# Earlier loads of the first values and queries, later loads of w_o and of the late latent queries

## The edit

The first pair's values get a place of their own in the buffer that held the tokens (x): blocks 0 to 11 are loaded at the beginning of the last key group, blocks 12 to 15 before the store of job LATE + 6. The first two heads' queries get a buffer that lies over h_f and are loaded before the store of job LATE + 1 (before: LATE + 4). The mask goes through another buffer and is loaded after the keys of the first two heads. Pair 1 is loaded without waiting for the last job. Of the latent queries two heads are loaded in the stick-breaking stage as before, and six at the start of the latent stage; the first half of w_o (2 MB) is loaded in the latent stage, after the values of its third pair.

```diff
-def load_pair_values(eng, W, R, L, pair):
+def load_pair_values(eng, W, R, pair, blocks=slice(0, TILES)):
...
+def values_arrived(pair):
+
+    return 16 * (pair // VALUE_RING + 1 + (pair % VALUE_RING == 0))
...
-        mask_raw = x[:, 0, 0:TG + 3 * P]
+        mask_raw = A["raw"][:, 0, 0:TG + 3 * P]
...
                 sp.wait_ge(turned, turn(g, KD))
+                if g == NG - 1:
+                    for i in range(2):
+                        sp.wait_ge(vals_stored[i], 16 * (g * 4))
+                    load_pair_values(sp, W, R, 0, slice(0, 4 * g))
...
                 if g == NG - 1:
-                    sp.dma_start(mask_raw, T["sb_mask"]).then_inc(mask_loaded, 16)
                     for i in range(2):
                         sp.wait_ge(keys_stored[i], 16 * (g * 4 + 2))
-                    for h in range(KEY_RING):
+                    for h in range(2):
+                        load_head_keys(sp, W, R, h)
+                    sp.wait_ge(ada_used, ADA)
+                    sp.dma_start(mask_raw, T["sb_mask"]).then_inc(mask_loaded, 16)
+                    for h in range(2, KEY_RING):
                         load_head_keys(sp, W, R, h)
...
-                    if g == NG - 1 and j == LATE + 4:
-                        load_queries(sp, W, R, slice(0, 2), R["first_q_loaded"])
+                    if g == NG - 1 and j == LATE + 1:
+                        sp.wait_ge(turn_low, read(g, READS))
+                        load_queries(sp, W, R["first_q"], slice(0, 2), R["first_q_loaded"])
+                    if g == NG - 1 and j == LATE + 6:
+                        for i in range(2):
+                            sp.wait_ge(vals_stored[i], FIRST_VALUES[i])
+                        load_pair_values(sp, W, R, 0, slice(4 * g, TILES))
...
-            for i in range(2):
-                sp.wait_ge(K["vals_stored"][i], K["first_values"][i])
-            load_values(0)
-            load_queries(sp, W, R, slice(2, HEADS), R["q_loaded"])
+            load_queries(sp, W, sq[:, 2:HEADS, :], slice(2, HEADS), R["q_loaded"])
+            load_values(1)
             sp.wait_ge(K["job_done"], K["jobs"])
-            load_values(1)
...
-            for half in range(2):
-                sp.dma_start(L["mq"][half * HD:(half + 1) * HD, :, :].bitcast(F32), W["q"][HEADS:2 * HEADS].rearrange("h p t -> p h t")).then_inc(l_loaded, 16)
+            load_queries(sp, W, L["mq"][:, 0:2, :], slice(HEADS, HEADS + 2), l_loaded)
             load_values(3)
...
             load_values(4)
-            for i in range(2):
-                sp.dma_start(F["down_raw"][:, i, :, :], output_rows(T, i)).then_inc(wo_loaded, 16)
...
             for h in (2, 3):
                 sp.wait_ge(S["z_done"], S["heads_scored"][HEADS - 4 + h])
                 load_keys(h)
+            load_queries(sp, W, mq[:, 2:HEADS, :], slice(HEADS + 2, 2 * HEADS), mq_loaded)
             sp.wait_ge(S["pv_done"], S["units"])
             load_values(1)
...
                 load_values(pair)
+                if pair == 2:
+                    for i in range(2):
+                        sp.dma_start(F["down_raw"][:, i, :, :], output_rows(T, i)).then_inc(wo_loaded, 16)
+            sp.wait_ge(wo_loaded, 32)
...
+                    if k == 2:
+                        pe.wait_ge(mq_loaded, 32)
```

More of the change, by code:

```diff
@@ L543, in load_head_keys, with load_queries @@
     eng.dma_start(head_keys(R, h).bitcast(F32), W["k"][h]).then_inc(R["k_loaded"][h % KEY_RING], 16)
-def load_pair_values(eng, W, R, L, pair):
+def load_pair_values(eng, W, R, pair, blocks=slice(0, TILES)):
     side, at = pair // 4, pair % 4
-    source = W["v"][side][:, at * 2 * P:(at + 1) * 2 * P].rearrange("(b p) n -> p b n", p=P)
-    eng.dma_start(L["vpair"][:, pair % VALUE_RING, :, :].bitcast(F32), source).then_inc(R["v_loaded"][pair % VALUE_RING], 16)
-def load_queries(eng, W, R, heads, loaded):
+    source = W["v"][side][:, at * 2 * P:(at + 1) * 2 * P].rearrange("(b p) n -> p b n", p=P)[:, blocks, :]
+    eng.dma_start(R["vpair"][pair % VALUE_RING][:, blocks, :].bitcast(F32), source).then_inc(R["v_loaded"][pair % VALUE_RING], 16)
+def values_arrived(pair):
+    return 16 * (pair // VALUE_RING + 1 + (pair % VALUE_RING == 0))
+def load_queries(eng, W, to, heads, loaded):
     for half in range(2):
-        eng.dma_start(R["hq"][half * HD:(half + 1) * HD, heads, :].bitcast(F32), W["q"][heads].rearrange("h p t -> p h t")).then_inc(loaded, 16)
+        eng.dma_start(to[half * HD:(half + 1) * HD, :, :].bitcast(F32), W["q"][heads].rearrange("h p t -> p h t")).then_inc(loaded, 16)
 def phase_keys(nc, T, W, R, A, r, shared):
@@ L683, in low_of @@
             return h_l[:, k, :] if k < KD else lat_l[:, k - KD, :]
+        last_value = value_slot(NG - 1, SBV + 3)
+        FIRST_VALUES = [16 * sum(v % 2 == i for v in range(last_value + 1)) for i in range(2)]
         @block.sync
@@ L1055, in _ @@
                     mm.then_inc(job_done, 1)
-        last_value = value_slot(NG - 1, SBV + 3)
         return {
@@ L1061, in phase_keys @@
             "keys_stored": keys_stored, "vals_stored": vals_stored, "rot_stored": rot_stored, "stores": 16 * NG * 4, "rot_stores": 16 * NG,
-            "first_values": [16 * sum(v % 2 == i for v in range(last_value + 1)) for i in range(2)],
         }
@@ L1108, in phase_stick_breaking @@
         y_low_made, y_sum_made, y_made = s.sem("y_low_made"), s.sem("y_sum_made"), s.sem("y_made")
-        wo_loaded, tables_made = s.sem("wo_loaded"), s.sem("tables_made")
+        tables_made = s.sem("tables_made")
         block = s.block()
@@ L1135, in load_values @@
                     sp.wait_ge(pv_done, LAST_OF[2 * (pair - VALUE_RING) + 1] + 1)
-                load_pair_values(sp, W, R, L, pair)
-            for i in range(2):
-                sp.wait_ge(K["vals_stored"][i], K["first_values"][i])
-            load_values(0)
-            load_queries(sp, W, R, slice(2, HEADS), R["q_loaded"])
+                load_pair_values(sp, W, R, pair)
+            load_queries(sp, W, sq[:, 2:HEADS, :], slice(2, HEADS), R["q_loaded"])
+            load_values(1)
             sp.wait_ge(K["job_done"], K["jobs"])
-            load_values(1)
             for i in range(2):
@@ L1277, in scores @@
                 keys = head_keys(R, h)
+                queries = (R["first_q"] if h < 2 else sq)[:, h, :]
                 if kind == X:
                     for part in range(2):
-                        pe.matmul(out, sq[:, h, part * OWN:part * OWN + P], keys[:, TG:2 * TG], start=part == 0, stop=False, skip_group_check=True)
+                        pe.matmul(out, queries[:, part * OWN:part * OWN + P], keys[:, TG:2 * TG], start=part == 0, stop=False, skip_group_check=True)
                     for part in range(2):
                         at = part * OWN + P
-                        pe.matmul(out[0:HALF, :], sq[:, h, at:at + HALF], keys[:, 3 * TG:4 * TG], start=part == 0, stop=False, skip_group_check=True)
+                        pe.matmul(out[0:HALF, :], queries[:, at:at + HALF], keys[:, 3 * TG:4 * TG], start=part == 0, stop=False, skip_group_check=True)
                     masked(out, CROSS).then_inc(z_done, 1)
@@ L1288, in scores @@
                     at = part * OWN + tile * P
-                    mm = pe.matmul(out, sq[:, h, at:at + P], keys[:, j * TG:(j + 1) * TG], start=part == 0, stop=part == 1 and kind in (0, 1), skip_group_check=True)
+                    mm = pe.matmul(out, queries[:, at:at + P], keys[:, j * TG:(j + 1) * TG], start=part == 0, stop=part == 1 and kind in (0, 1), skip_group_check=True)
                 if kind == B:
@@ L1312, in values @@
                     at_least(pe, y_made, h - 1)
-                    pe.wait_ge(v_loaded[h // 2 % VALUE_RING], 16 * (h // 2 // VALUE_RING + 1))
+                    pe.wait_ge(v_loaded[h // 2 % VALUE_RING], values_arrived(h // 2))
                     if h == 0:
@@ L1318, in value @@
                 def value(block):
-                    return L["vpair"][:, h // 2 % VALUE_RING, block, (h % 2) * P:(h % 2 + 1) * P]
+                    return R["vpair"][h // 2 % VALUE_RING][:, block, (h % 2) * P:(h % 2 + 1) * P]
                 for b in range(4):
@@ L1350, in phase_stick_breaking @@
             "z_done": z_done, "pv_done": pv_done, "left_made": left_made, "low_made": low_made, "y_sum_made": y_sum_made, "y_made": y_made,
-            "l_loaded": l_loaded, "wo_loaded": wo_loaded, "tables_made": tables_made, "units": N, "heads_scored": [at + 1 for at in LAST_OF],
+            "l_loaded": l_loaded, "tables_made": tables_made, "units": N, "heads_scored": [at + 1 for at in LAST_OF],
         }
@@ L1363, in phase_latent_attention @@
     with Scope(nc, "m", r, shared) as s:
-        vpair = L["vpair"]
+        vpair = R["vpair"]
         mq, mq_r, krot = L["mq"], L["mq_r"], L["krot"]
@@ L1394, in phase_latent_attention @@
         own_loaded, xn_done = s.sem("own_loaded"), s.sem("xn_done")
+        mq_loaded, wo_loaded = s.sem("mq_loaded"), s.sem("wo_loaded")
```

(23 more changed lines are left out.)

## What the kernel has to compute

```python
z = jnp.einsum('bqhd,bkhd->bhqk', q_blk, k_pre).astype(jnp.float32) * (SB_HEAD_DIM ** -0.5)
log_keep = jnp.where(strict, jax.nn.log_sigmoid(-z), 0.0)
log_later = lax.cumsum(log_keep, axis=3, reverse=True) - log_keep
w = jnp.where(strict, jnp.exp(jax.nn.log_sigmoid(z) + log_later), 0.0)
return jnp.einsum('bhqk,bkhd->bqhd', w.astype(v_pre.dtype), v_pre)
...
mix = jnp.concatenate([sb_y, mla_y], axis=-1) @ w_o[l]
```

## Baseline

| | before |
|---|---|
| median of 3 runs | 856.8 us |
| the profiled execution's own time | 857.14 us |
| span of its slowest core (of 8, 837.2 to 855.6) | 855.6 us |
| PE busy | 727.3 us (85%) |
| DVE busy | 495.5 us (58%) |
| ACT busy | 355.5 us (42%) |
| POOL busy | 256.7 us (30%) |
| packets of the SyncE queue, share of 16 DMA engines | 65.1% |

### Profiler output for the unedited kernel

The page is one execution under the profiler, slowest core; times in us unless marked ns, Lnnn a source line. Parts: engine busy times, 40 slices in busy tenths (PEclk is TensorE's granted clock), DMA queues, the critical chain, the costliest instruction groups (busy, mean ns, idle before and its releaser), DMA issues. The chain is left out here.

```text
span 855.6 us, 12952 instructions; the slowest of 8 cores (837.2 to 855.6 us)
## 1 busy us (share of the span) xinstructions
PE 727.3 (85%) x4002; PEld 615.3 (72%) x4002; DVE 495.5 (58%) x771; ACT 355.5 (42%) x591; POOL 256.7 (30%) x193
## 2 busy tenths in 40 slices
PE   0857999999999999995688779997857989999992
PEld 0535878788788878874477658886746979999991
DVE  4473477847766783624689776775464463333326
ACT  3104543521342252123377345665543535555530
POOL 0003352310140131010445421354075673334420
PEclk9976999999999999997899898999987989999997
DMA  8995556876696681888969998530584545666401
GB/s 264 312 332 171 173 154 200 303 202 187 216 263 182 185 266 62 222 311 226 254 204 266 258 276 315 198 100 1 147 295 149 156 159 166 180 184 189 149 1 49
DMA packets 79154, 169.61 MB, mean 198 GB/s; under 512 B 4176, under 2 KB 44016, under 8 KB 75888
## 3 DMA queue, kind: packets, MB, share of 16 engines
q1 hardware_dynamic: 79088, 168.79, 65.1%
HBM read 129.71 MB, written 39.06 MB: 197 GB/s over the span
## 5 line engine op out<-in xcount | busy, mean ns | idle before, releaser
L1806 POOL TENSOR_TENSOR f_up_l<-f_up_raw,r_kv 128x2048 fp32r<-128x2048 f32 x16 | 75.9, 4746 | 108.8 <-ACT r_kv L1760 108.8
L1875 DVE TENSOR_TENSOR f_a_l<-f_act,f_a_h 128x256 fp32r<-128x256 f32 x32 | 29.5, 923 | 84.0 <-ACT f_a_h L1794 83.8
L107 PE MATMUL f_ps_u<-r_wk,r_kv 128*128 128x256 f32 x256 | 72.9, 285 | 0.1
L108 PE MATMUL f_ps_u<-r_wk,f_up_l 128*128 128x256 f32 x256 | 72.8, 284 | 0.0
L109 PE MATMUL f_ps_u<-r_wk,r_kv 128*128 128x256 f32 x256 | 72.7, 284 | 0.0
L1837 DVE TENSOR_TENSOR f_down_l<-r_down_raw,f_down_h 128x2048 fp32r<-128x2048 f32 x18 | 44.6, 2480 | 41.2 <-ACT f_down_h L1765 41.2
L107 PE MATMUL f_ps_d<-f_down_h,f_a_h 128*128 128x512 f32 x128 | 51.3, 401 | 4.6 <-DVE f_a_l L1875 4.6
L1765 ACT ACTIVATE f_down_h<-r_down_raw 128x2048 fp32r<-128x2048 f32 x20 | 38.1, 1911 | 33.9 <-PE f_ps_d L109 33.9
L107 PE MATMUL a_ps<-a_h_h,a_wk_h 128*128 128x512 f32 x128 | 49.9, 390 | 1.7 <-PEq L83 1.7
L108 PE MATMUL f_ps_d<-f_down_h,f_a_l 128*128 128x512 f32 x128 | 51.1, 399 | 0.0
L107 PEld LDWEIGHTS f_ps_u<-r_wk,r_kv 128*128 128x128 f32 x256 | 49.6, 194 | 1.6 <-issue 0.5
(11 more groups left out here) (330 smaller groups left out, 2029.3 us busy)
## 6 DMA issues: line engine op xcount, KB each, us to landing
a_raw<-ada_later SPq DMA_DIRECT2D x32, 512.0 KB, 5.0
v_scratch<-k_vals SPq DMA_DIRECT2D x32, 512.0 KB, 4.6
l_vpair<-v_scratch SPq DMA_DIRECT2D x8, 2048.0 KB, 14.3
f_up_raw<-w_up SPq DMA_DIRECT2D x16, 1024.0 KB, 7.0
r_down_raw<-w_down SPq DMA_DIRECT2D x16, 1024.0 KB, 6.1
k_scratch<-k_keys SPq DMA_DIRECT2D x28, 512.0 KB, 4.4
b_ada<-ada_first SPq DMA_DIRECT2D x8, 1024.0 KB, 16.5
a_x<-x SPq DMA_DIRECT2D x16, 512.0 KB, 9.1
```

The costliest lines, as they stand in the source:

```text
L107: pe.matmul(out, wh, xh, start=first, stop=False)
L108: pe.matmul(out, wl, xh, start=False, stop=False)
L1806: nc.gpsimd.tensor_tensor(up_l[:, i % SLOTS, :, :], up_raw[:, i % SLOTS, :, :], up_h[:, i % SLOTS, :, :].bitcast(F32), ALU.subtract).then_ ...
L1875: nc.vector.tensor_tensor(a_l[:, f % 3, :], act2[:, f % 2, :], a_h[:, f % 3, :].bitcast(F32), ALU.subtract).then_inc(al_made, 1)
```

## On the chip

The kernel now needs 0.96% less time.

The changed kernel takes 0.9904 of the time before, with a 95% interval of 0.9881 to 0.9928: of 858.08 us (the median of the kernel before, measured beside it) that is 8.2 us less. The median of all its 20 runs is 850.85 us.

The account below looks back on a forecast made before the run. Bound by a hand-over, then VectorE's chain: 2 to 3 us at the start plus waits of 3.65, 5.0 and 2.0 us made 11 to 13 on TensorE, perhaps 8 to 9 given back, 0.5 allowed for the latent stage: 848.5 us (842 to 855).

Parts of the forecast that it names:

- The wait for the first pair of values, 3.65 us: Start of the stick-breaking stage: the wait of 3.65 us at 418.96 should go.
- The 5.0 us wait for the fourth pair: Stick-breaking stage: TensorE's longer wait for a pair of values, 5.0 us, should go, with 1.5 MB less ahead of its transfer.
- The first queries' early load is worth 2 to 3 us at the start: After the last key group: TensorE's 9.0 us wait is worth about 4 us at most; 2 to 3 us counted.
- some ten jobs: Last key group: the first queries were to come some ten jobs sooner.
- A wait of 2.0 us for the later queries goes or shrinks: After the last key group: TensorE's 2.0 us standstill for the later queries should go or shrink.
- VectorE gives back part of 11 to 13 us, leaving 8 to 9: TensorE saves 11 to 13 us together; VectorE, 96% busy in a good stretch, gives back perhaps 8 to 9 us of it.
- The latent stage pays 0.5 us for the loads that it takes over: Latent stage: takes in 3.5 MB later, with the last keys behind w_o; 0.5 us allowed.
- The way to slower: End of key stage: ScalarE stalls behind mask and stores; late loads hold up latent heads: 861 us; slower had chance 0.07.

## Review

### Why the prediction was right, and the step that missed

The forecast was 848.5 us from 856.8, a gain of 8.3 us, with two waits for values as the core of it. Measured was a ratio of 0.9904 (0.9881 to 0.9928), 8.2 us of 858.08. The total was right; its parts were not all, and that it came out so close is partly luck: 2 to 3 us were counted for the first queries, which were worth nothing, and the first values were worth more than the 3.65 us counted for their wait.

**The main cause** is that two pairs of values no longer arrive late. The stretch from the last key tile before the value jobs to the latent stage's first product fell from 140.4 to 131.8 us (medians over the cores), and the two stages behind it changed by 0.5 us or less (the latent stage took 95.8 us before, the finish 254.9). The early loads (first values and first queries) are worth 4.5 us alone (140.4 to 135.9 with the late loads undone) and 5.8 us on top of the late loads (137.6 to 131.8). The late loads (six heads' latent queries and w_o moved to the latent stage) are worth 2.8 us alone and 4.1 us on top. Each path adds to the same 8.6 us. The two ways of counting a part differ by 1.3 us, and each number is from one execution, so the split is no sharper than that.

- *The wait for the first pair of values, 3.65 us, should go.* It went, and it was worth more than its length. With the first values' early load undone and all else changed, the wait was back with 1.7 to 5.0 us on every core, and the stretch was 139.7 us in place of 131.8. That run's size is not sharp: five of its eight cores have a median of 137.6, so 5.8 us. With the wait TensorE's granted clock in the 10 us from the first product with values was 0.66 to 0.83 on six of the eight cores, with the change 0.84 to 1.00 on all, so part of the loss can be the lower clock's; how much was not separated.
- *The 5.0 us wait for the fourth pair should go, since 1.5 MB less stands ahead of its transfer.* It went: on one core the pair's 2 MB landed 13.8 us after issue, where it took 21.8 before, and 22.2 with the late loads put back (9.6 to 13.8, 17.8 to 22.1 and 18.6 to 22.5 us over all cores). TensorE's wait came back with them on every core, 1.5 to 5.3 us. The late loads are worth 2.8 to 4.1 us, and 3.9 to 4.3 us counted from the first product with values. The Trainium skill, "DMA: Bandwidth & Descriptors", in "Queues, rings and completion order", says that each DMA engine takes up what SyncE queued on it in ring order; the trace agrees, as with 1.5 MB less issued ahead of it the pair landed 8.0 us sooner after its issue on that core. Of w_o nothing was separated by a run; it was issued after the fourth pair had arrived, so it can't have held that pair up.
- *The first queries' early load is worth 2 to 3 us at the start.* This is the step that missed. The 8.8 us wait (core 7) vanished and the first scan came 3.3 us sooner (47.2 to 43.9 us behind the last key tile), but the point where GpSimd and ScalarE need the last value stores landed came 1.8 us later (50.4 to 52.2), and the first split can't pass it. The last value store was issued 42.7 us behind the last key tile in place of 41.8, and GpSimd went on 9.6 us behind that issue in place of 8.9 (medians). With only the first queries put back to their old place the stretch was 130.7 us against 131.8: their early load is worth nothing that can be seen here. (The forecast also had these loads moved by some ten jobs; the program's order moves them by five.) The prediction had named that wait for the stores and had still counted a gain ahead of it.
- *A wait of 2.0 us for the later queries goes or shrinks.* On one core it fell from 1.1 us to none; over all cores from at most 2.0 us to at most 0.7.
- *VectorE gives back part of 11 to 13 us, leaving 8 to 9.* The size came out, for another reason: what was missing was the queries' share. Of the other waits nothing was given back that can be seen: on one core they were 9.1 us (8.0 for values, 1.1 for the later queries), and its stretch fell by 11.5 us (144.3 to 132.8). Behind the first values VectorE is indeed the limit now, busy 19.68 of 20 us late in the stage on one core (13.16 before), and the stretch from there to the latent stage is 74.7 to 75.8 us on all cores, where it was 78.5 to 86.5.
- *The latent stage pays 0.5 us for the loads that it takes over.* It paid nothing that can be seen: 95.4 us, 95.8 before (medians).
- *The way to slower, with the mask behind two key loads and late loads in the latent stage, at 861 us.* ScalarE did not stall more: its waits for value stores in the key stage fell from 23.3 to 15.9 us on one core. With the mask put ahead of the key loads the stretch was 132.8 us, so its place costs nothing that can be seen. With 0.5 MB of loads moved from ahead of the last value stores to behind them GpSimd went on no sooner (52.8 us behind the last key tile against 52.2), but there the last store was itself issued 3.5 us later (46.2 against 42.7) and GpSimd went on 6.9 us behind it in place of 9.6. Why the last value stores land as late as they do stays open.

That a wait can cost TensorE more than its length is seen in the granted clock: in the 20 us around the fourth pair's wait it was 0.83 on one core before, 0.83 with the late loads undone, and 1.00 after the change. The Trainium skill, "TensorE: Matmul & The Clock Gate", in "What's actually happening", says that the clock goes between half and full by how busy TensorE has lately been; the trace agrees.

### What to carry to other kernels

A long wait in the profile is worth only what lies between its end and the next thing that everybody has to wait for: here 8.8 us of waiting for queries were worth nothing, because the stores behind them gated the stage, while two waits of 3 to 5 us for values, behind which no other wait held the stage, were worth all of the gain. When a load arrives late, look at what one queue holds ahead of it, and move what is needed a stage later behind it. Before counting a gain at a hand-over, list every wait of every engine there, stores that must land included.

### What the runs showed of the hardware

The time in which a load of 2 MB lands followed what stood ahead of it: 13.8 us with 0.5 MB of latent queries issued before it, 21.8 us with 2 MB, on a core that moved about 250 GB/s there (255 before and 251 after, from 460 to 480 us). SyncE's issue of two loads of queries took 8.54 us with 2 MB of values issued just before them and 2.03 us with 0.5 MB (over all cores 6.1 to 9.5 us and 1.8 to 2.5): an issue alone can hold up all that SyncE has to do next. And on the core compared TensorE's waits of 3.4 to 5.1 us for values came with mean granted clocks of 0.66 to 0.83 in the stretch around or behind them, where 1.00 was granted without such a wait; with the late loads undone, three cores whose wait for the fourth pair was 1.5 to 1.9 us were granted 1.00 in that stretch all the same.
